# Expert down weights read in 16 KB runs a partition instead of two 8 KB runs

**Profile.** One profiled execution on the slowest core, in us unless ns is written; L12 is line 12 of the kernel. 1 busy time (PEld: TensorE's weight loads), 2 busy tenths in 40 slices (PEclk: granted clock), 3 DMA queues, 4 the chain that ended last, 5 costly groups with the idle time before them and its releaser, 6 DMA issues.

```text
span 2318.1 us, 31599 instructions
## 1 busy us (share of the span) xinstructions
PE 2033.3 (88%) x12828; PEld 1385.4 (60%) x12828; DVE 1032.3 (45%) x1523; ACT 709.4 (31%) x1072; POOL 69.5 (3%) x118
## 2 busy tenths in 40 slices
PE   9899778786788886787877999999999999999998
PEld 7754223242265532242324888877887888887886
DVE  4651001010276400010104776676776776676776
ACT  5531001010144210010202333564333333464333
POOL 0100000000020000000000000000000000000000
PEclk9999999999999999899988999999999999999999
DMA  5379999999952799999998564335564655335550
GB/s 193 146 285 426 426 426 422 425 422 426 412 206 87 292 426 426 423 424 426 423 426 303 180 210 170 121 117 193 171 205 139 200 183 198 110 128 168 195 183 26
DMA packets 195849, 623.96 MB, mean 269 GB/s; under 512 B 17622, under 2 KB 129336, under 8 KB 163000
## 3 DMA queue, kind: packets, MB, share of 16 engines
q1 hardware_dynamic: 195768, 622.84, 69.5%
HBM read 621.76 MB, written 1.05 MB: 269 GB/s over the span
## 4 chain that ended last, share of the span: by engine, by line
PE 59%; DMA 31%; DVE 4%; ACT 3%; SPq 2%; issue 1%; POOL 0%; DVEq 0%; POOLq 0%; ACTq 0%
DMA weight_ring<-in_w 29%; PE psum L2799 14%; PE psum L625 11%; PE psum L2773 10%; PE psum L2802 7%; PE psum L2210 4%; PE psum L2193 4%; SPq L181 2%; DMA norm_cols<-in_ffn_norm 1%; PE psum L2220 1%; PE psum L2328 1%; PE psum L440 1%; PE psum L2095 1%; PE psum L2317 1%; DVE x_both L504 1%
## 5 line engine op out<-in xcount | busy, mean ns | idle before, releaser
L2193 PE MATMUL psum<-weight_ring,arena 128*32 128x256 f32 x3968 | 269.9, 425 | 111.7 <-DMA weight_ring<-in_w 111.7
L2799 PE MATMUL psum<-x_both,up_hi 128*128 128x512 f32 x1408 | 358.3, 397 | 8.0 <-DVE x_both L504 7.9
L2799 PEld LDWEIGHTS psum<-x_both,up_hi 128*128 128x128 f32 x1408 | 260.1, 190 | 64.4 <-issue 8.2
L2210 PE MATMUL psum<-weight_ring,arena 128*32 128x512 f32 x1024 | 240.1, 648 | 50.2 <-DMA weight_ring<-in_w 44.7
L2193 PEld LDWEIGHTS psum<-weight_ring,arena 128*32 128x32 f32 x3968 | 129.5, 119 | 252.9 <-DMA weight_ring<-in_w 146.1
L2296 DVE TENSOR_TENSOR arena<-arena,psum 128x256 f32<-128x256 f32 x32 | 13.5, 421 | 458.3 <-PE psum L2193 458.3
L625 PE MATMUL psum<-w_hi,x_both 128*128 128x384 f32 (+3 forms) x896 | 207.8, 362 | 4.9 <-DVE mix_lo L760 1.9
L2847 DVE TENSOR_TENSOR up_lo<-weight_ring,up_hi 128x2048 fp32r<-128x2048 f32 x88 | 201.3, 2292 | 18.7 <-ACT up_hi L2821 18.4
L2802 PEld LDWEIGHTS psum<-x_both,up_lo 128*128 128x128 f32 x1408 | 189.8, 188 | 13.9
L2859 DVE TENSOR_REDUCE arena<-psum 128x256 f32<-128x512 f32 x176 | 113.4, 686 | 182.4 <-PE psum L2802 182.1
L2802 PE MATMUL psum<-x_both,up_lo 128*128 128x256 f32 x1408 | 193.5, 279 | 0.0
(11 more groups left out here) (358 smaller groups left out, 2316.1 us busy)
## 6 DMA issues: line engine op xcount, KB each, us to landing
weight_ring<-in_w SPq DMA_DIRECT2D x188, 2048.0 KB, 25.0
weight_ring<-in_ffn_wg SPq DMA_DIRECT2D x44, 1024.0 KB, 5.5
weight_ring<-in_ffn_wu SPq DMA_DIRECT2D x44, 1024.0 KB, 8.1
weight_ring<-in_ffn_wd SPq DMA_DIRECT2D x44, 1024.0 KB, 5.0
weight_ring<-in_w_in SPq DMA_DIRECT2D x14, 1536.0 KB, 6.8
weight_ring<-in_w_o SPq DMA_DIRECT2D x4, 2048.0 KB, 16.5
arena<-in_w SPq DMA_DIRECT2D x4, 2048.0 KB, 12.7
weight_ring<-in_ple_gate_w SPq DMA_DIRECT2D x4, 2048.0 KB, 24.9
```

The source lines that it names most:

```text
L2193: last = pe.matmul(ps[j * CAP:(j + 1) * CAP, 4 + k // 2, 0:QW], tokens[:, cc, :], w[:, c, j * QW:(j + 1) * QW], start=cc == 0, stop=cc == ...
L2210: last = pe.matmul(ps[j * CAP:(j + 1) * CAP, 6 + h, :], hc[:, i, j * CAP:(j + 1) * CAP], w[:, jj, i, h, :], start=i == 0, stop=i == 1)
L2799: last = pe.matmul(ps[:, 4 + 2 * f + h, :], w_part[:, f, h, c, :], x_both[:, :, c, :], start=c == 0, stop=False, skip_group_check=True)
```

**Old kernel.**

- time, median of 3 runs: 2315.84 us (2314.18 to 2320.25)
- profiled execution, its own time: 2319.89 us
- its span: 2318.1 us
- TensorE busy: 2033.3 us, 88%
- VectorE busy: 1032.3 us, 45%
- ScalarE busy: 709.4 us, 31%
- moved: 623.96 MB, 269 GB/s over the span
- mean granted TensorE clock: 0.953
- 240 to 600 us (experts of layer 0): TensorE busy, clock, DMA: 269.66 of 360 us, 0.91, 425 GB/s
- 800 to 1200 us (experts of layer 1): TensorE busy, clock, DMA: 309.06 of 400 us, 0.91, 425 GB/s

**Computes.**

```python
def expert_choice_moe(x, router_w, w1, w3, w2):
    cap = EC_CAPACITY_FACTOR * s // N_EXPERTS
    aff = jax.nn.softmax(jnp.einsum('bsd,de->bse', x, router_w).astype(jnp.float32), axis=-1)
    gates, idx = lax.top_k(aff.transpose(0, 2, 1), cap)
    xg = jax.vmap(lambda xb, ib: xb[ib])(x, idx)
    hid = jax.nn.silu(jnp.einsum('becd,edf->becf', xg, w1)) * jnp.einsum('becd,edf->becf', xg, w3)
    ye = jnp.einsum('becf,efd->becd', hid, w2) * gates[..., None].astype(x.dtype)
    return jax.vmap(lambda yb, ib: jnp.zeros((s, d), x.dtype).at[ib.reshape(-1)].add(yb.reshape(-1, d)))(ye, idx)
```

**Change tried.** The halves of w2 are cut otherwise. Before, a half held two quarters of the 1024 hidden columns, and partition p received rows 2p and 2p+1 of each of these quarters: two runs of 8 KB. After, a half holds 512 consecutive rows, and partition p receives rows 4p to 4p+3 of them: one run of 16 KB. The hidden columns are turned to match: eight products of `hidden` with half of the identity take the place of two transposes, and each half of w2 is then multiplied for all four groups of 32 columns, each group with one of the four rows.

```diff
         def down_half(which):
 
             def loads(slot, e):
-                w = t["w2"][layer, bass.ds(e, 1)].rearrange("e (j p i) n -> p (e j) (i n)", p=P, i=2)
-                j0 = which * QUADS // 2
-                return [(slot.rearrange("p (j f) -> p j f", j=QUADS // 2), w[:, j0:j0 + QUADS // 2, :])]
+                w = t["w2"][layer, bass.ds(e, 1)].rearrange("e (k p r) n -> p (e k) (r n)", p=P, r=4)
+                return [(slot, w[:, which, :])]
             return loads
...
         def down(pe, slot_unit, arrival, at):
             pe.wait_ge(hid.sem, at(hid, 1))
-            for i in range(2):
-                last = pe.transpose(ps[:, 4, i * P:(i + 1) * P], hidden[:, bass.ds(i, P, 2)], ident[:, :])
+
+            for r in range(4):
+                for odd in range(2):
+                    turned_rows = ps[odd * (P // 2):(odd + 1) * (P // 2), 4, 0:2 * P]
+                    last = pe.matmul(turned_rows.rearrange("p (k r t) -> p r k t", k=2, r=4)[:, r],
+                                     hidden[:, bass.ds(r, P // 2, 4)],
+                                     ident.rearrange("p (k o t) -> p o k t", k=2, o=2)[:, odd], start=True, stop=True)
             last.then_inc(h_turned.sem, 1)
             pe.wait_ge(h_kept.sem, at(h_kept, 1))
             for k in range(2):
-                w = stream.slot(slot_unit + 4 + k).rearrange("p (j i h n) -> p j i h n", j=QUADS // 2, i=2, h=2)
+                w = stream.slot(slot_unit + 4 + k).rearrange("p (r h n) -> p r h n", r=4, h=2)
                 pe.wait_ge(stream.arrived[(slot_unit + 4 + k) % WEIGHT_SLOTS], arrival(slot_unit + 4 + k))
                 for h in range(2):
-                    for i in range(2):
-                        for jj in range(QUADS // 2):
-                            j = k * QUADS // 2 + jj
-                            last = pe.matmul(ps[j * CAP:(j + 1) * CAP, 6 + h, :],
-                                             hc[:, i, j * CAP:(j + 1) * CAP], w[:, jj, i, h, :],
-                                             start=i == 0, stop=i == 1)
+                    for r in range(4):
+                        last = pe.matmul(ps[r * CAP:(r + 1) * CAP, 6 + h, :],
+                                         hc[:, k, r * CAP:(r + 1) * CAP], w[:, r, h, :],
+                                         start=k == 0, stop=k == 1)
                 last.then_inc(used, 1)
```

**Effect.** Run time stayed within half a per cent, down by 0.2%.

The changed kernel takes 2312.27 us in the median of 20 runs (2309.38 to 2315.04), the kernel before 2316.66 us (20 runs, 2313.03 to 2320.75): ratio 0.998, 95% interval 0.9973 to 0.9986. That is 4.4 us less (3.2 to 6.3 us by the interval), half of the 9 us forecast, and within 0.3%.

A forecast was written before the change was run, and what follows sets the result against it. The prediction took the experts' stages to be bound by the weight stream, with TensorE waiting for loads. From 2315.8 us it subtracted 5.5 for the stream and 3.6 for the last products: about 2307 us, range 2298 to 2315.

The forecast's parts named there:

- The stream's term: Loads of w2 in 16 KB packets run at 429.5 GB/s throughout, saving 3.2 to 7.1 us over both stages, 5.5 taken.
- the last load of each of the two stages is followed by its products: 1.8 us twice, 3.6 us: At both experts' stage ends, down products on four column groups finish 1.8 us sooner, saving 3.6 us in all.
- the way to the other side: Idler TensorE gets a lower clock, slowing both stages' ends; turning eats four groups' gain, packet size worthless: 2319 us; slower 0.06.
- The 1.8 us itself: A load's 16 down products, 3.63 us on two column groups, should take about 1.8 us on four.
- May cost half a microsecond more, ahead of a landing that TensorE waits for anyway: Eight small products turning the hidden rows, replacing two transposes of 0.48 us, may add half a microsecond, hidden by waiting.
- 3.6 us of waiting gained inside the loop, worth nothing: Inside the expert loop, shorter down products give TensorE 3.6 us more waiting per expert, with no time saved.

**Why the prediction was wrong.**

The forecast was 2307 us, 9 us faster: 5.5 us from a faster stream and 3.6 us from shorter products behind the last load of each of the two experts' stages. Measured were 2312.27 us against 2316.66, 4.4 us faster.

**Main cause of the measured outcome: the stream alone.** With w2 in runs of 16 KB the stream reads 427 GB/s instead of 425 in both stages (240 to 600 and 800 to 1200 us), and an expert takes 29.37 us instead of 29.53. By the bytes moved the rate rose by 0.48 and 0.54%; over some 876 us in which the stream runs without a gap (about 180 to 618 and 790 to 1228 us) this is about 4.5 us, the size of the measured gain. In the traces the last load of a stage came 2.8 and 2.7 us sooner, counted from the first expert's products. With the four column groups alone, and 8 KB runs, it came within 0.1 us of where it was, and the time was 2317.34 us against 2318.47 (interval 0.9983 to 1.0004), no clear gain. With the 16 KB runs, and four groups only for the first eight experts, the last load came 2.3 us sooner in both stages, the end behind it was as before the change, and the time was 0.998 of the kernel before, the same as the whole change.

**The stream's term was of the right kind and, as far as the runs can tell, of the right size.** It was taken as 3.2 to 7.1 us, and 5.5 in the sum. The rate gives about 4.5 us, the two last loads in the traces 5.4. Its upper end came from taking 429.5 GB/s, the rate of stretches with 16 KB packets alone, for the rate of the whole stage; the stages reach 427.

**The step that failed: "the last load of each of the two stages is followed by its products: 1.8 us twice, 3.6 us".** The products did become short, 1.92 us at full clock instead of 3.63, but neither stage ended sooner for it: in the first TensorE's clock took it back, and the second does not end with TensorE.

In the first stage TensorE now waits longer ahead of each load, and what follows such a wait often runs at the lower of its two levels, 1.2 instead of 2.4 GHz. At the end of the stage it waited 2.17 us, the last load's products took 2.92 us at a granted clock of 0.64, and the scatter behind them, which took 3.67 us at 1.00 before, took 5.62 us with 0.50 over its first 3.8. From the last load's landing to VectorE's start it was 7.55 us, before 6.47: in place of 1.8 us gained, 1.1 us lost in this trace. Over the 26 experts from the fourth of each stage on, the second down load's products and the scatter together took 3.63 + 3.67 = 7.30 us before and on average 2.96 + 4.43 = 7.39 us after: the second load's products ran slow in 21 of the 26 cases, the scatter in 9. (The 3.63 is the mean of the 11 cases before in which the load's products stand alone in the timeline.) With the wait ahead of the second load filled with products of zeros, in eight experts, products and scatter took 1.92 and 3.67 us in all eight; the two ends of stages among them ran at 1.00. The forecast had named this, last products slowed by a lower clock after more idle time, only as the way to the other side, and had left it out of the sum. The Trainium skill, TensorE: Matmul & The Clock Gate, section HAM oscillation — how this bites in real kernels, describes products that are shorter than the wait for the next slice and so start each time at the lower level; the trace agrees in the main, in 21 of 26 cases and not in every one.

In the second stage the last products are not on the path, and neither is the scatter; the forecast had looked at the end of the first stage and taken both to be alike. SyncE issues the next block's loads back to back, from 1.5 us before the last load lands, and behind them, 21.3 us later in the kernel before and the changed one alike, the small load of the norm's columns, which the next block's first products wait for. The last load's products took 3.13 us after 1.97 us of waiting, against 3.63 us on two groups before (1232.87 to 1236.50 us), and nothing waited for the difference: the issue at 1231.73 us (1236.48 before) began 3.6 us after the start of these products in both, and with the four groups alone, where they took 1.92 us, also 3.6 us after it. The faster stream does count here, by 2.7 us, but the small load then took 10.13 us to land instead of 8.88, which gave 1.25 of them back in this trace.

**The 1.8 us itself was reached by a faulty step.** It was read from 32 up products in 3.62 us against 16 down products in 3.63 us. But the up products have 256 columns and the down products 512, which makes the two equal in work, and the granted clock was 0.53 over those up products and 1.00 over the down products. The two mistakes, each close to a factor of two, cancelled: at full clock the 32 up products take 1.93 us, and on four groups the 16 down products take 1.92.

**"May cost half a microsecond more, ahead of a landing that TensorE waits for anyway" was half right.** The eight turning products take 1.18 us instead of 0.48. Inside the loop this costs nothing. But at the head of each stage, behind the gathering of the tokens, TensorE is late and no landing is waited for. With the 16 KB runs on two groups an expert took 19.15 us there instead of 18.44, slots came free too late, and the stream lost 1.9 and 2.0 us in gaps; the time was 2317.61 us against 2318.47, no gain. In the change as made the four groups take an expert to 17.42 us and there is no gap. That is what the groups are worth: they pay for the turning. (The trace of the runs alone is of the fastest of its 11 runs; its last loads nevertheless came 0.5 and 0.6 us later than before the change, counted from the first expert's products.) "3.6 us of waiting gained inside the loop, worth nothing" was right.

One more look at the sizes, from single traces: from the first expert's products to the first product of the next stage, both stages added, the kernel before took 472.68 + 481.63 = 954.3 us, the changed one 951.2, the four groups alone 952.7, the runs alone 956.9, and four groups at the head only 950.6. The changed kernel and the one with four groups at the head are shortest, as in the medians; the runs alone are longest here, while their median is the kernel before's. How much of the 1.6 us of the groups alone is real is left open: in that trace both ends happened to run at full clock (4.78 us from the last load to VectorE, against 6.47), and how often an end does so from one execution to the next is not known. The untouched mixer between the stages took 137.9 to 142.2 us in the same traces, so differences of 2 us in one trace are not to be read as the change's.

**What to carry to other kernels.**

Where a stage is bound by its stream, a gain on the engine behind it shows only at the head of the stage, while the engine is late, and at the end; read both places apart from the steady middle, and look for gaps in the stream at the head. Work taken out of a TensorE that already waits can be paid for in its clock: price what follows the last landing at the clock that the longer wait will bring, and follow the chain past the end of the stage to see whether TensorE is on it at all. When one row is used to scale another, check that both have the same columns and the same granted clock.

**What the runs showed of the hardware.**

- From 8 KB to 16 KB packets on a third of the traffic the stream went from 425 to 427 GB/s: small, but steady: the window from 240 to 600 us read 427 GB/s in all six traces with 16 KB runs and 425 in both with 8 KB.
- TensorE on float32, 128x32 stationary: 16 instructions of 512 columns take 3.63 us when they alternate between two column groups and 1.92 us on four, at a granted clock of 1.00.
- SyncE took 0.71 to 4.02 us to issue a load of 1 MB while others were queued, 16.15 us for the five ahead of the small load in both kernels' traces; the 4 KB load issued behind them landed 8.88 to 10.13 us later.
- Turning a float32 tile of 128x256 took 0.48 us as two transposes and 1.18 us as eight products with half of the identity.
- Reading the moving float32 operand with a step of four elements doubled the time of the products: 128 instructions of 256 columns took 14.84 instead of 7.11 us. The Trainium skill, SBUF — State Buffer, section Door 1: The DMA port swizzle, says that accesses which cross to a new 16-byte line each time pay a penalty; the run agrees, since a step of four floats does so at every element. The same note puts the free stride for float32 at 4; a step of exactly four was not free here.
